# A bidirectional retention and Fourier layer: value weights centred on chip, the group norm as a mean square with a power on GpSimd, other PSUM banks

### What is the reference?

```python
D_MODEL, BATCH, SEQ, CTX_LEN = 1024, 16, 2048, 256
N_RET_HEADS, RET_HEAD_DIM, RET_CHUNK, EPS = 4, 128, 128, 1e-6

def gated_retention(o, r_gate, gn_gain):          # o (B, L, 4 heads, 128)
    mu = jnp.mean(o, axis=-1, keepdims=True)
    var = jnp.mean(jnp.square(o - mu), axis=-1, keepdims=True)
    o = ((o - mu) * lax.rsqrt(var + EPS)).reshape(o.shape[0], o.shape[1], D_RET)
    return o * gn_gain * jax.nn.silu(r_gate)

def reference(...):
    h_c = modulate(rms_norm(ctx, g_pre), shift_c, scale_c)
    _, _, qc, kc, vc, _ = jnp.split(h_c @ w_in, IN_SPLITS, axis=-1)
    _, st_fwd, st_bwd = bidirectional_retention(split_heads(qc) * QK_SCALE, split_heads(kc),
                                                split_heads(vc), decay_logit, zero_state, zero_state)
    h = modulate(rms_norm(x, g_pre), shift, scale)
    f_in, f_gate, q, k, v, r_gate = jnp.split(h @ w_in, IN_SPLITS, axis=-1)
    q, k = axial_rotary(split_heads(q), row, col) * QK_SCALE, axial_rotary(split_heads(k), row, col)
    # per head and direction, chunk by chunk, with decays:
    #   out = (q k^T * decay) v + (q * q_decay) state;  state = chunk_decay * state + (k * k_decay)^T v
    ret, _, _ = bidirectional_retention(q, k, split_heads(v), decay_logit, st_fwd, st_bwd)
    y = jnp.concatenate([fourier_branch(f_in, f_gate, w_fourier),
                         gated_retention(ret, r_gate, ret_gn_gain)], axis=-1) @ w_out
    return x + gate * rms_norm(y, g_post)
```

### What was edited?

Five things change. (1) VectorE subtracts from each row of a head's value weights its mean over the 128 columns (CEN), for each weight load; the first head's load is cut into value, query-key and gate parts. (2) The head norm has no mean: ScalarE squares and sums each chunk (GSQ), GpSimd adds EPS and raises to -0.5 (RT), and VectorE scales a piece of four chunks at once (N). (3) This goes piece by piece, and the output pieces use the banks 4 and 5 in turn. (4) The ring of X, KV, SC, OTp, F and the context is worked out ahead and takes the banks 2, 3, 6, 7, from token tile 12 of the first head on. (5) The RMS norm at the start takes the same power on GpSimd in place of square root and reciprocal; the second head's weight load is issued after RS(7), the third's after XN 19, both from within the order.

```diff
@@ pool_program
-    load_head(0, 0)
+    dma(out=M.WINR[0][:, :, 256:384], in_=win_v[:, :, 1280:1408]).then_inc(s.up("winv", by=16), 16)
+    dma(out=M.WINR[0][:, :, 0:256], in_=win_v[:, :, 1024:1280]).then_inc(s.up("winqk", by=16), 16)
+    dma(out=M.WINR[0][:, :, 384:512], in_=win_v[:, :, 1408:1536]).then_inc(s.up("wing", by=16), 16)
...
+    e.memset(M.mhalf, -0.5).then_inc(s.up("mhalf"), 1)
...
+        def RS(k):
+            q.wait_ge(("ssq0", 2 * k + 1))
...
+            e.tensor_scalar(out=M.ve[k % 2], in0=M.ssq[k % 2], scalar1=EPS, scalar2=None, op0=ALU.add).then_inc(
+                s.up("ve0", k), 1)
...
+            e.tensor_tensor(out=M.rs[k % 2], in0=M.ve[k % 2], in1=M.mhalf[:, 0:2], op=ALU.pow).then_inc(
+                s.up("rs0", k), 1)
+            if k == 7:
+                load_head(0, 1)
...
+        def RT(h, p):
+            part = slice(4 * p, 4 * p + 4)
+            q.wait_ge(("gsq", b, h, p))
+            e.tensor_scalar(out=M.gve[:, part], in0=M.gsq[:, part], scalar1=EPS, scalar2=None, op0=ALU.add).then_inc(
+                s.up("gve", b, h, p), 1)
+            q.wait_ge(("gve", b, h, p))
+            e.tensor_tensor(out=M.grs[:, part], in0=M.gve[:, part], in1=M.mhalf, op=ALU.pow).then_inc(
+                s.up("grs", b, h, p), 1)
@@ pe_program
         def CP(h):
-            q.wait_ge(("winr%d" % h, 0), ("h0", CTX_GROUP, 1), ("h1", CTX_GROUP, 7))
+            q.wait_ge(("cen", 0, h), ("h0", CTX_GROUP, 1), ("h1", CTX_GROUP, 7))
             for bb in range(NB):
-                k = 6 + bb if h else ring.next()
+                k = RING[0, "CP", h, bb]
...
         def P(h, t):
+            if (b, h, t) == (0, 0, 0):
+                q.wait_ge(("winqk",))
             if b:
-                q.wait_ge(("hT", t // 4, 7), ("winr%d" % h, 1 if h >= 2 else 0))
+                q.wait_ge(("hT", t // 4, 7), ("cen", 1 if h >= 2 else 0, h))
...
         def O(h, p):
...
-            q.wait_ge(bank.take(4 + p, "On", b, h, p))
+            q.wait_ge(bank.take(4 + p % 2, "On", b, h, p))
...
@@ LATE
-        2: [("KV", 1, 2), ("ST", 0, 3)], 3: [("ST", 1, 2), ("SC", 3)],
-        4: [("KV", 1, 1), ("PT", 3), ("O", 3)], 5: [("ST", 1, 1), ("BN", 3), ("KV", 1, 0), ("O", 2)],
-        6: [("ST", 1, 0), ("BN", 2)], 7: [("O", 1)], 8: [("BN", 1), ("O", 0)], 9: [("BN", 0)], 10: [("T",)], 11: [("N", 3)],
-        12: [("N", 2)], 13: [("N", 1), ("OTp", 3)], 14: [("N", 0), ("OT", 3), ("OTp", 2)], 15: [("OT", 2), ("OTp", 1)],
-        16: [("OT", 1), ("OTp", 0)], 17: [("OT", 0)]}
+        2: [("KV", 1, 2), ("ST", 0, 3)], 3: [("ST", 1, 2), ("SC", 3), ("KV", 1, 1)],
+        4: [("PT", 3), ("ST", 1, 1), ("O", 3)], 5: [("GSQ", 3), ("KV", 1, 0), ("O", 2)],
+        6: [("RT", 3), ("GSQ", 2), ("ST", 1, 0)], 7: [("N", 3), ("RT", 2), ("O", 1)],
+        8: [("GSQ", 1), ("OTp", 3), ("N", 2), ("O", 0)], 9: [("RT", 1), ("GSQ", 0), ("OT", 3), ("OTp", 2)],
+        10: [("N", 1), ("RT", 0), ("OT", 2)], 11: [("OTp", 1), ("N", 0)], 12: [("OT", 1), ("OTp", 0)], 13: [("OT", 0)]}
+CENTRES = {(0, 0, 16): 1, (0, 1, 9): 2, (0, 2, 9): 3, (1, 0, 15): 2, (1, 1, 15): 3}
+def ring_banks():
+    banks, wide = {}, [False]
+    used = itertools.count()
+    def take(*key):
+        ring = (2, 3, 6, 7) if wide[0] else (2, 3)
+        banks[key] = ring[next(used) % len(ring)]
+    for b in range(NB):
+        def project(h, t):
+            wide[0] = wide[0] or h > 0 or t >= 12
...
@@ act_program
-        def RS(k):
-            q.wait_ge(("ssq0", 2 * k + 1), ("eps",), ("rs0", k - 2) if k >= 2 else None)
-            act(M.sd[k % 2], M.ssq[k % 2], ACTF.Sqrt, bias=M.eps).then_inc(s.up("sd0", k), 1)
...
-        def N(h, p):
-            q.wait_ge(("nb", b, h))
-            for c in range(4 * p, 4 * p + 4):
-                ins = act(M.O[:, c, :], ps[4 + p][:, c % 4 * 128:(c % 4 + 1) * 128], ACTF.Identity,
-                          scale=M.rrs[0][:, c:c + 1], bias=M.nb[0][:, c:c + 1])
-            ins.then_inc(s.up("On", b, h, p), 1)
+        def GSQ(h, p):
+            q.wait_ge(("out", b, h, 4 * p))
...
+            for c in range(4):
+                ins = act(M.gj[:, c, :], ps[4 + p % 2][:, c * 128:(c + 1) * 128], ACTF.Square, scale=128.0 ** -0.5,
+                          accum_out=M.gsq[:, 4 * p + c:4 * p + c + 1])
+            ins.then_inc(s.up("gsq", b, h, p), 1)
@@ dve_program (BN and T go)
+        def CEN(h):
+            q.wait_ge(("winr%d" % h, b) if b or h else ("winv",))
+            wv = M.WINR[h][:, :, 256:384]
+            chain(e.tensor_reduce(out=M.wm, in_=wv, op=ALU.add, axis=mybir.AxisListType.X))
+            chain(ts(M.wm, M.wm, -1.0 / 128, None, ALU.mult))
+            tt(wv, wv, M.wm.unsqueeze(2).to_broadcast([128, 8, 128]), ALU.add).then_inc(s.up("cen", b, h), 1)
...
+        def N(h, p):
+            q.wait_ge(("grs", b, h, p))
+            tt(M.O[:, 4 * p:4 * p + 4, :], ps[4 + p % 2].rearrange("p (c e) -> p c e", c=4),
+               M.grs[:, 4 * p:4 * p + 4].unsqueeze(2).to_broadcast([128, 4, 128]), ALU.mult).then_inc(
+                   s.up("On", b, h, p), 1)
```

More of the change, by code:

```diff
@@ L150, in take @@
         return was
[L153 to L161, removed]
 class Mem:
@@ L214, in __init__ @@
         self.eps = v32(take(4), 1)
+        self.mhalf = v32(take(16), 4)
+        self.ve = [v32(take(8), 2) for _ in range(2)]
+        self.wm = v32(take(32), 8)
         self.ssq, self.sd, self.rs, self.oss, self.osd, self.ors = [[v32(take(8), 2) for _ in range(2)]
@@ L282, in __init__ @@
         self.st = [[v32(take(512), 128) for _ in range(2)] for _ in range(2)]
-        self.bn = v32(take(16 * 6 * 4), 96).rearrange("p (c s) -> p c s", c=16)
-        self.rvar, self.rtA, self.rtB, self.rrs, self.mean, self.nb = [self.small(16) for _ in range(6)]
+        self.gj = v16(take(1024), 512).rearrange("p (c e) -> p c e", c=4)
+        self.gsq, self.gve, self.grs = [v32(take(64), 16) for _ in range(3)]
         assert self.off <= TOT, (self.off, TOT)
@@ L308, in vi @@
         return self.RI[:, o // 4: o // 4 + n]
-    def small(self, n):
-        o = self.take(4 * n)
-        return self.v32(o, n), self.vi(o, n)
     def W(self, ic, c0, c1):
@@ L342, in sp_program @@
         if u == 8:
-            q.wait_ge(("winr0", 0))
+            q.wait_ge(("wing",))
         if u >= 12:
@@ L438, in pool_program @@
         dma(out=out, in_=in_).then_inc(s.up("const", s.total.get("const", 0), by=16), 16)
[L441 to L445, removed]
+    e.memset(M.mhalf, -0.5).then_inc(s.up("mhalf"), 1)
+    q.wait_ge(("mhalf",))
     def loads(b, h, sd, p):
@@ L468, in start, with CP @@
             e.tensor_copy(out=M.S[:, 1, 15, :], in_=M.S0[:, b, h, 1, :]).then_inc(s.up("S0c", b, h), 1)
+        def RS(k):
+            q.wait_ge(("ssq0", 2 * k + 1))
+            if k >= 2:
+                q.wait_ge(("rs0", k - 2))
+            e.tensor_scalar(out=M.ve[k % 2], in0=M.ssq[k % 2], scalar1=EPS, scalar2=None, op0=ALU.add).then_inc(
+                s.up("ve0", k), 1)
+            q.wait_ge(("ve0", k))
+            if k >= 2:
+                q.wait_ge(("xn0", 2 * k - 3))
+            e.tensor_tensor(out=M.rs[k % 2], in0=M.ve[k % 2], in1=M.mhalf[:, 0:2], op=ALU.pow).then_inc(
+                s.up("rs0", k), 1)
+            if k == 7:
+                load_head(0, 1)
+        def CP(h):
+            if h == 0:
+                q.wait_ge(("xn0", 19))
+                dma(out=M.WADG, in_=wada_v[:, :, 2048:3072]).then_inc(s.up("wadg", by=16), 16)
+                load_head(0, 2)
+        def RT(h, p):
[6 more added lines that the diff above has]
+                s.up("grs", b, h, p), 1)
         def ST(h, sd, p):
@@ L476, in ST @@
             loads(b, h, sd, p)
-        retention_order(b, ST=ST)
+        retention_order(b, RS=RS, S0=CP, ST=ST, RT=RT)
         if b == 0:
@@ L492, in pe_program @@
 def pe_program(q, s, M):
-    e, bank, ring = q.e, Banks(), Ring(2, 3)
+    e, bank = q.e, Banks()
     ps, psb, W = M.ps, M.psb, M.W
@@ L572, in S0 @@
             q.wait_ge(("ck", h), ("cv", h))
-            k = 5 if h else ring.next()
+            k = RING[0, "S0", h]
             q.wait_ge(bank.take(k, "S0", h))
@@ L615, in F @@
                 q.wait_ge(("U%d" % (r > U_ON_ACT), b, r - 1))
-                k = ring.next()
+                k = RING[b, "F", r]
                 q.wait_ge(bank.take(k, "X", b, r - 1))
@@ L621, in P @@
         def P(h, t):
+            if (b, h, t) == (0, 0, 0):
+                q.wait_ge(("winqk",))
             if b:
-                q.wait_ge(("hT", t // 4, 7), ("winr%d" % h, 1 if h >= 2 else 0))
+                q.wait_ge(("hT", t // 4, 7), ("cen", 1 if h >= 2 else 0, h))
             else:
-                q.wait_ge(("h0", GROUP_OF_X[t // 4], 1), ("h1", GROUP_OF_X[t // 4], 7), ("winr%d" % h, 0))
+                q.wait_ge(("h0", GROUP_OF_X[t // 4], 1), ("h1", GROUP_OF_X[t // 4], 7), ("cen", 0, h))
             k = MAIN[b, "P", h, t]
@@ L633, in RG @@
         def RG(h, tg):
+            if (b, h, tg) == (0, 0, 0):
```

(81 more changed lines are left out.)

### Where does the old version spend its time?

How to read it: one execution, slowest core, us unless ns; L and a number is a source line. 1 busy time by engine, 2 the same in 40 slices (tenths; PEclk the granted TensorE clock), 3 DMA queues, 4 the chain that set the end, 5 groups by cost and what they waited for, 6 DMA issues and landing times.

```text
span 755.8 us, 13633 instructions; the slowest of 8 cores (746.8 to 755.8 us)
## 1 busy us (share of the span) xinstructions
PE 611.7 (81%) x4272; PEld 355.5 (47%) x4272; DVE 406.2 (54%) x929; ACT 407.3 (54%) x779; POOL 108.0 (14%) x301
## 2 busy tenths in 40 slices
PE   0328667979799797799888899989989898778994
PEld 0315444655566454445444455645646455443441
DVE  2034655675766752412466655665766652424876
ACT  6038844473662952554777656284572852643332
POOL 4000021222213130000012121212213121000000
PEclk9999979999999999999999999999999998999998
DMA  8999556069993047530199996003000018440784
GB/s 184 178 205 309 89 69 101 1 90 162 168 158 67 2 65 101 130 68 1 58 219 214 180 137 87 2 1 112 1 2 2 1 22 136 116 62 1 235 294 166
DMA packets 30305, 79.35 MB, mean 105 GB/s; under 512 B 2966, under 2 KB 13462, under 8 KB 30108
## 3 DMA queue, kind: packets, MB, share of 16 engines
q1 hardware_dynamic: 14988, 49.62, 26.1%
q0 software_dynamic: 15248, 28.88, 25.3%
HBM read 77.99 MB, written 25.17 MB: 136 GB/s over the span
## 4 chain that ended last, share of the span: by engine, by line
PE 57%; DVE 12%; DMA 10%; ACT 10%; issue 9%; POOL 1%; DVEq 1%; another core or an unknown queue 0%; SPq 0%; ACTq 0%; POOLq 0%
PE ps L629 14%; PE ps L705 11%; ACT R L890 8%; PE ps L637 6%; DMA R<-w_in 6%; PE ps L510 6%; PE ps L612 4%; DVE R L1092 4%; DMA R<-R 4%; DVE R L1084 3%; DVE R L1089 2%; PE ps L566 2%; PE ps L657 2%; ACT L890 1%; PE ps L647 1%
## 5 line engine op out<-in xcount | busy, mean ns | idle before, releaser
L890 ACT ACTIVATE R<-ps 128x512 bf16<-128x512 f32 (+6 forms) x366 | 217.2, 626 | 289.2 <-PE ps L629 99.8
L629 PE MATMUL ps<-R 128*128 128x384 bf16 x1024 | 188.8, 333 | 24.0 <-DMA R<-w_in 10.5
L629 PEld LDWEIGHTS ps<-R 128*128 128x128 bf16 x1024 | 97.9, 100 | 87.9 <-issue 33.3
L1084 DVE TENSOR_TENSOR R<-R 128x1024 bf16<-128x1024 bf16 (+4 forms) x212 | 111.9, 567 | 23.3 <-ACT R L890 12.4
L1092 DVE SCALAR_TENSOR_TENSOR R<-R,ps 128x128 f32<-128x128 f32 x240 | 83.3, 347 | 76.6 <-PE ps L657 45.1
L705 PE MATMUL ps<-R 128*128 128x512 bf16 x512 | 113.3, 379 | 0.3 <-DVE R L1084 0.3
L475 POOL CAST R<-R 128x128 bf16<-128x128 f32 x240 | 72.5, 303 | 258.3 <-DVE R L1092 258.2
L890 ACT ACTIVATE R<-R 128x512 bf16<-128x512 bf16 (+7 forms) x164 | 96.1, 624 | 6.5 <-DMA R<-x 2.2
L1084 DVE TENSOR_TENSOR R<-ps,R 128x512 bf16<-128x512 f32 (+2 forms) x82 | 50.3, 633 | 57.4 <-PE ps L540 48.2
L705 PEld LDWEIGHTS ps<-R 128*128 128x128 bf16 x512 | 49.4, 98 | 57.6 <-issue 1.3
L890 ACT ACTIVATE R<-ps,R 128x128 bf16<-128x128 f32 (+1 forms) x138 | 56.4, 517 | 24.9 <-DVE R L1092 23.8
(11 more groups left out here) (70 smaller groups left out, 505.7 us busy)
## 6 DMA issues: line engine op xcount, KB each, us to landing
R<-x SPq DMA_DIRECT2D x48, 512.0 KB, 7.1
out<-R POOLq DMA_DIRECT2D x16, 512.0 KB, 9.3
out<-R SPq DMA_DIRECT2D x16, 512.0 KB, 4.1
R<-w_in POOLq DMA_DIRECT2D x6, 1024.0 KB, 18.9
R<-w_ada POOLq DMA_DIRECT2D x8, 512.0 KB, 24.0
R<-w_out POOLq DMA_DIRECT2D x2, 2048.0 KB, 18.6
R<-R SPq DMA_DIRECT2D x64, 64.0 KB
R<-ctx SPq DMA_DIRECT2D x4, 512.0 KB, 14.6
```

What stands on the lines that cost most here:

```text
L629: ins = e.matmul(ps[k][:, 0:384], M.hT[:, ic, t * 128:(t + 1) * 128], W(ic, 1024 + h * 512, 1408 + h * 512), start=ic == 0, stop=ic == 7)
L890: return e.activation(out=out, in_=in_, func=func, **kw)
L1084: return e.tensor_tensor(out=out, in0=in0, in1=in1, op=op)
```

### How fast was the old version?

| | before |
|---|---|
| median of 3 runs (range) | 754.97 us (754.52 to 755.84) |
| profiled execution | 758.14 us |
| its span, slowest core (others from 746.8) | 755.8 us |
| TensorE busy | 611.7 us (81%) |
| VectorE busy | 406.2 us (54%) |
| ScalarE busy | 407.3 us (54%) |
| GpSimd busy | 108.0 us (14%) |

### Faster or slower?

Slower: a run takes 3.1% more time than it did.

The kernel after takes 780.36 us (median of 4 runs, 776.09 to 784.63) against 755.4 us before: a ratio of 1.0314, 95% interval 1.0273 to 1.0354. It is 25 us slower.

A forecast was written before the change was run, and what follows sets the result against it. TensorE was taken to set the pace in the retention heads, its idle stretches there being waits for a bank. Ring -14, ScalarE at the start -4, first weights 0 and new bind +8 gave -10, so 745 us, range 731 to 760.

The forecast's parts named there:

- The bind of the two output banks: In each head, the second pair of pieces waits for the first pair's norm: 1 us in eight heads, 8 us lost.
- The forecast's own way to the other side: State updates queue behind square, power, norm: each head loses 3 us, 24 against 18 won, 761 us; chance of slower 0.23.
- The gain of the four-bank ring: Transposes (14.7 us) and key-value products (4.4 us) stop waiting for VectorE to empty banks: 14 of 19 us won.
- The centring, 0 us: VectorE centres the first value weights (about 2.6 us) before the first projection: 0 us; the later five centrings: 0 us.
- ScalarE's relief at the start: Between 60 and 80 us, GpSimd's power takes some six us of square-root table loads off ScalarE: 4 us won.
- ScalarE's own load about level: Norming (49.2 us) and head-norm table loads go, about 64 us of squares come, so ScalarE's load stays about level.

### Why was the prediction wrong?

The forecast was 745 us, 10 us faster; the kernel takes 780.4 us, 25 us slower (ratio 1.0314). The main cause is that the change puts new waits into VectorE's and GpSimd's fixed orders, and TensorE stands behind them, for the norm in every head and for late weights on the slowest core. With the last two output pieces of each head (and their norm) two steps later and the last head's weights loaded 60 us earlier, 19 us of the 25 are gone (1.0065 against the kernel before); without the centring as well, all are (0.9998).

- **The bind of the two output banks: right in kind, too small.** The step was this: with two banks for four output pieces, the second pair has to wait until the first pair is normed. The prediction gave it 1 us in each of eight heads, 8 us, from a chain of 6 us beside 5 us of other work. Measured were 27.5 us of waits, 3.5 us in six heads and 2.0 in two, and the chain took 8.2 us beside 4.7 us of other work. Its operations are not what was missed: the four squares took 1.1 us, not 2.0, the add and the power 1.4 with the gap between them, the norm 0.7. What was left out is what stands between power and norm in the orders, 2.8 us: a state's cast behind the power on GpSimd, a state update, and the next head's rotary (2.2 us) ahead of the norm on VectorE. Left out too was the clock: behind the waits of 3.5 us it was 0.5 for 3.3 us or more. With the output products two steps later the waits fell to 2.6 us and the kernel by 16 us. The forecast's own way to the other side had the size, 3 us a head, but the order the other way round (state updates behind the norm), and 761 us.
- **The gain of the four-bank ring, 14 us: the failed step that carried the sum.** The transposes' waits for a bank went (14.7 us), but in their place the output products wait 27.5 us, and once these are moved out of the way the same transposes wait 16 us for the norm of their piece. With the two edits above and no centring the kernel is level with the one before, where 14 us of gain should have put it near 0.98. With two banks instead of four the new order is 26 us slower (789.1 against 763.0 us), so the ring does work, but the piecewise order uses up what it gives.
- **The centring, 0 us: wrong twice.** Its work was sized nearly right (2.8 us, forecast 2.6), but where it stands was not looked at. For the last head it makes VectorE wait in its order for weights that TensorE alone used to need, and later: on one core the load took 63.4 us against 8 to 45 us on the others, VectorE stood still for 17.1 us, and the metric is the slowest core. Issuing that load 60 us earlier took 11 us off. And for the second head it stands right ahead of the context products: TensorE waited 2.0 to 3.3 us there on the eight cores of the kernel after. Leaving the centring out, with that load already early, gave a further 5 us.
- **ScalarE's relief at the start, 4 us won: the load fell, the time did not.** Table loads went from 27 to 6, busy time between 60 and 80 us from 18.45 to 13.87 us. With square root and reciprocal put back at the start (five loads more) the kernel takes the same time (1.0066 against 1.0065). The loads of the head norms were not tried apart. The Trainium skill, page "ScalarE: Activation LUTs", section "What ACT_TABLE_LOAD costs", puts a switch at a load of about 1283 ns and a drain of about 1380 ns. The 1283 ns are this trace's; a drain of that length is not in it: in the kernel before, a load starts at 64.45 us, 0.01 us behind the operation ahead of it, and the next operation starts 0.02 us behind the load.
- **ScalarE's own load about level: not so.** Its busy time fell by 41 us, from 407.3 to 366.3. The prediction added a square (0.31 us) and the reading of its sum (0.19) to 64 us in all, but the two overlap: the squares of a piece start 0.25 us apart, 32 us in all. The time won there did not shorten TensorE's idle time.

Two things stay open. The two edits give 1.4% and 2.1% singly and 2.5% together; why they overlap was not tried. In the one trace with the output products moved and the load left late, that load was late on no core, and the cores differ by 16 us all the same, with the clock. And what made the one load take 63.4 us was not tried either: 6 us behind its issue, at 171.5 us, a copy of 8 MB from memory to memory goes out on the same core and ends at 232.4 us, 3 us behind the load; but on another core, with the same copy 6 us behind, the load landed in 8 us.

### What carries over to other kernels?

When work moves to another engine, price not only its duration but its place: go through that engine's order and add what stands ahead of each new wait, for a bank that is freed one chain later passes all of it on. An operation that waits for a DMA belongs behind everything else that its engine owes to others, or its load far ahead, and the slowest of eight cores pays for the latest landing. A wait for a bank that a wider ring would take away is only a gain if the data behind it is there earlier; look at what the same instruction will wait for next.

### What did the runs show of the hardware?

- The same 1 MB weight load, issued at the same point of the program, landed after 8.2 us on one core and 63.4 us on another of the same run; the rest lay between.
- Behind a wait of TensorE of 3.5 us, six times on one core, the granted clock was 0.50 for 3.3 us or more each time. Behind waits of 2.2 us it fell to 0.50 in 8 of 11 cases (two cores, with the output products two steps later), and in three it stayed at 1.00.
- GpSimd's power of a 128x4 tile took 1084 ns and of a 128x2 tile 733 ns, with an add of 262 and 383 ns ahead of it; in the kernel before, ScalarE's operations on 128x2 tiles took 292 ns and VectorE's reciprocal of one 166 ns.
- A square of a 128x128 tile (285 ns) and the reading of its sum (215 ns) overlap on ScalarE: they follow one another every 0.25 us, and four take 1.1 us. Four of the scaled copies with two operands per row that they replace (496 ns each) took 1.5 us.
- In the Fourier part the first products behind the projections wait for the shuffles by DMA: 1.8 us before, 10 us with the wide ring, 1.7 us with the narrow one (over both batch elements). Why the wait is longer with the wide ring was not tried.
